# Expert biases of a mixture-of-experts loop: three of four sent to all partitions and added by VectorE

**Trace summary.** How to read it: one execution, slowest core, us unless ns; L and a number is a source line. 1 busy time by engine, 2 the same in 40 slices (tenths; PEclk the granted TensorE clock), 3 DMA queues, 4 the chain that set the end, 5 groups by cost and what they waited for, 6 DMA issues and landing times.

```text
span 2949.2 us, 41378 instructions
## 1 busy us (share of the span) xinstructions
PE 2878.5 (98%) x14988; PEld 2301.8 (78%) x14988; DVE 2014.6 (68%) x2262; ACT 1602.4 (54%) x1749; POOL 549.8 (19%) x479
## 2 busy tenths in 40 slices
PE   8999999998999999999999899999999999999999
PEld 4687888765788888877777688888888888888887
DVE  8551233578621236836763699999999999999998
ACT  5242223336522224434532577777777777777775
POOL 1002100013112100003100132322222222222231
PEclk9899999998999999999999999999999999999999
DMA  8322322221032232110022699999999999999995
GB/s 350 145 100 93 120 88 86 90 74 44 26 132 86 100 114 93 58 72 1 1 86 86 220 413 384 381 384 388 386 386 386 387 386 385 381 385 382 382 382 221
DMA packets 88924, 638.87 MB, mean 217 GB/s; under 512 B 10449, under 2 KB 11665, under 8 KB 26097
## 3 DMA queue, kind: packets, MB, share of 16 engines
q1 hardware_dynamic: 78592, 599.97, 52.0%
q0 software_dynamic: 9936, 36.75, 4.6%
q10 hardware_dynamic: 288, 0.65, 0.1%
HBM read 611.28 MB, written 26.05 MB: 216 GB/s over the span
## 4 chain that ended last, share of the span: by engine, by line
PE 51%; DVE 3%; POOL 1%; issue 1%; ACT 0%; SPq 0%; DMA 0%; DVEq 0%; ACTq 0%
PE banks L263 15%; PE banks L265 15%; PE banks L264 15%; PE banks L2177 1%; PE banks L3355 1%; PE banks L3215 1%; PE banks L3337 1%; PE banks L2166 1%; DVE stat L2319 1%; PE banks L2193 1%; DVE arena_rounded L3234 1%; DVE arena L2332 0%; POOL arena L2373 0%; PE banks L3321 0%; DMA arena_rounded<-bias_dram 0%
## 5 line engine op out<-in xcount | busy, mean ns | idle before, releaser
L3234 DVE TENSOR_TENSOR arena_rounded<-arena,arena_rounded 128x2048 fp32r<-128x2048 f32 x420 | 950.7, 2285 | 89.2 <-ACT arena_rounded L3230 89.2
L3230 ACT ACTIVATE arena_rounded<-arena 128x2048 fp32r<-128x2048 f32 x420 | 801.8, 1918 | 207.5 <-PE banks L265 132.8
L263 PE MATMUL banks<-arena_rounded,operand_rounded 128*128 128x512 f32 (+1 forms) x2064 | 817.6, 396 | 3.3 <-DVE small_rounded L3526 1.3
L264 PE MATMUL banks<-arena_rounded,operand_rounded 128*128 128x512 f32 (+1 forms) x2064 | 801.9, 389 | 0.0
L265 PE MATMUL banks<-arena_rounded,operand_rounded 128*128 128x512 f32 (+1 forms) x1504 | 583.3, 388 | 0.0
L263 PEld LDWEIGHTS banks<-arena_rounded,operand_rounded 128*128 128x128 f32 x2064 | 387.9, 188 | 83.9 <-issue 4.5
L264 PEld LDWEIGHTS banks<-arena_rounded,operand_rounded 128*128 128x128 f32 x2064 | 388.3, 188 | 76.5 <-issue 1.0
L265 PEld LDWEIGHTS banks<-arena_rounded,operand_rounded 128*128 128x128 f32 x1504 | 282.5, 188 | 58.7
L263 PE MATMUL banks<-operand_rounded,arena_rounded 128*128 128x512 f32 (+2 forms) x712 | 267.5, 376 | 5.3 <-PE banks L265 5.2
L264 PE MATMUL banks<-arena_rounded,arena_rounded 128*128 128x512 f32 (+1 forms) x688 | 266.8, 388 | 0.0
L265 PE MATMUL banks<-operand_rounded,arena_rounded 128*128 128x512 f32 (+2 forms) x712 | 263.9, 371 | 0.0
(11 more groups left out here) (519 smaller groups left out, 3876.7 us busy)
## 6 DMA issues: line engine op xcount, KB each, us to landing
arena<-in_gate SPq DMA_DIRECT2D x140, 1024.0 KB, 7.7
arena<-in_up SPq DMA_DIRECT2D x140, 1024.0 KB, 7.8
arena<-in_down SPq DMA_DIRECT2D x140, 1024.0 KB, 5.8
arena<-in_dense SPq DMA_DIRECT2D x62, 2048.0 KB, 7.7
arena<-in_dense SPq DMA_DIRECT2D x6, 1024.0 KB, 5.6
small<-in_rows SPq DMA_DIRECT2D x7, 512.0 KB, 8.1
resid<-in_x SPq DMA_DIRECT2D x4, 512.0 KB, 8.2
expert_sums<-operand SPq DMA_DIRECT2D x4, 512.0 KB, 4.4
```

What stands on the lines that cost most here:

```text
L263: nc.tensor.matmul(out, left[0], right[0], start=start, stop=False)
L264: nc.tensor.matmul(out, left[0], right[1], start=False, stop=False)
L3230: nc.scalar.activation(high[q % NHI], raw[:, q, :], ACT.Copy).then_inc(high_ready, 1)
L3234: nc.vector.tensor_tensor(low[q], raw[:, q, :], high[q % NHI].bitcast(F32), ALU.subtract).then_inc(low_ready, 1)
```

**Timings so far.**

- time, median of 3 runs: 2948.45 us (2945.43 to 2949.97)
- span of the profiled execution: 2949.2 us
- busy: PE, DVE, ACT, POOL: 98%, 68%, 54%, 19%
- mean granted clock of TensorE: 0.991
- blocks (140 loads of `in_gate`, 4 a block): 35
- one block in the loop (305 of `take_low`, 12 a block, in 900 us): 35.4 us
- bias products of the loop (4 a block): 140, 387 ns each
- chain that ended last: PE 51%, DVE 3%, POOL 1%

**Task.**

```python
def expert_block(args):                      # 128 tokens of one expert
    xe, e = args
    gate = jnp.minimum(xe @ w_gate[e] + b_gate[e], SWIGLU_LIMIT)
    up = jnp.clip(xe @ w_up[e] + b_up[e], -SWIGLU_LIMIT, SWIGLU_LIMIT)
    act = (up + 1) * (gate * jax.nn.sigmoid(SWIGLU_ALPHA * gate))
    return act @ w_down[e] + b_down[e]
yb = lax.map(expert_block, (xb, block_e)).reshape(-1, h.shape[-1])
y = yb[dest] * sorted_w[:, None].astype(h.dtype)
return jax.ops.segment_sum(y, sorted_tok, num_segments=t)
```

**Patch.** The up biases (raised by one, as before) and the gate biases also go to DRAM unsplit, in rows. For each block two DMAs send the expert's row to all 128 partitions: the first half of the gate bias (512 columns) and the whole up bias (1024). TensorE keeps the bias product of gate half 1 alone. VectorE adds the other three, gate half 0 into the SBUF tile `gate` (`add_gate`), both up halves into `up` ahead of the clip, which now works in SBUF. The sigmoid of half 0 moves from piece 2 to piece 3 and reads SBUF, `gate(b, 0)` moves from piece 3 to piece 4.

```diff
--- before.py
+++ after.py
@@ -2684,6 +2684,8 @@
     e["spread"], e["spread_again"] = (e["spread_twice"][:, :, n * NE:(n + 1) * NE] for n in range(2))
     e["tokens_dram"] = k.nc.dram_tensor("tokens_dram", (S, D + NE), F32, kind="Internal").ap()
     e["bias_dram"] = k.nc.dram_tensor("bias_dram", (2, 3, NE, D), F32, kind="Internal").ap()
+    e["bias_rows_dram"] = k.nc.dram_tensor("bias_rows_dram", (2, NE, D), F32, kind="Internal").ap()
+    e["bias_wide"] = e["bias"].bitcast(F32)
     e["bias_in"] = k.nc.alloc_semaphore(name="expert_biases_in")
     e["in"] = [k.nc.alloc_semaphore(name=f"expert_weights_in_{n}") for n in range(PIECES)]
     return e
@@ -2748,6 +2750,9 @@
     def sync(sp):
         split_of = lambda h: e["bias_dram"][h].rearrange("r e (q c) -> (e q) r c", c=QD)
         of_role = lambda part: part.rearrange("p (r c) -> p r c", c=QD)
+        sp.wait_ge(bias_up, 1)
+        sp.dma_start(e["bias_rows_dram"].rearrange("r e (q c) -> (e q) r c", c=QD),
+                     of_role(e["bias_raw"][:, 0:2 * QD])).then_inc(bias_up, 16)
         sp.wait_ge(bias_high, 1)
         sp.dma_start(split_of(0), of_role(e["bias_high"].bitcast(F32))).then_inc(bias_out, 16)
         sp.wait_ge(bias_low, 1)
@@ -2766,6 +2771,7 @@
         for q in range(SOON, EARLY):
             load_expert_piece(k, e, sp, q, 0)
         sp.wait_ge(rows_out, 16 * (ST + 1))
+        sp.wait_ge(bias_up, 1 + 16)
 
     def bias_entry(act):
         act.wait_ge(bias_up, 1)
@@ -2961,6 +2967,7 @@
         nc.gpsimd.memset(e["bias"][3 * NE:, D:2 * D].bitcast(F32), 0.0).then_inc(bias_zero, 1)
         pool.wait_ge(bias_high, 1)
         pool.wait_ge(bias_zero, 1)
+        pool.wait_ge(bias_up, 1 + 16)
         nc.gpsimd.tensor_tensor(e["bias_low"], e["bias_raw"], e["bias_high"].bitcast(F32), ALU.subtract).then_inc(bias_low, 1)
         pool.wait_ge(fed["added"], ST)
         pool.wait_ge(bias_low, 1)
@@ -3181,6 +3188,7 @@
      added) = (k.sem(f"last_{n}") for n in names)
     names = ("biased", "biases_act", "biases_dve", "sums_out", "turned", "high_ready")
     biased, biases_act, biases_dve, sums_out, first_turned, first_high = (k.sem(f"first_{n}") for n in names)
+    wide_in, up_added, gate_added = (k.sem(f"bias_{n}") for n in ("wide_in", "up_added", "gate_added"))
     sums_in = [k.sem(f"last_sums_in_{t}") for t in range(ST)]
 
     GATE_TOP = LIMIT / (1.0 + math.exp(-ALPHA * LIMIT))
@@ -3203,6 +3211,12 @@
     def block_number(engine, turn):
         return nc.s_assert_within(engine.snap(turn), 0, NBLK - 2,
                                   skip_runtime_bounds_check_because="only turns below the last block come here")
+
+    up_wide = e["bias_wide"][:, D:2 * D]
+
+    def load_wide(engine, expert):
+        engine.dma_start(e["bias_wide"][:, 0:NB], e["bias_rows_dram"][0, expert, 0:NB].partition_broadcast(P)).then_inc(wide_in, 16)
+        engine.dma_start(up_wide, e["bias_rows_dram"][1, expert].partition_broadcast(P)).then_inc(wide_in, 16)
 
     def gather_rows(pool):
         pool.indirect_dma_start(e["x_rows"], None, e["tokens_dram"],
@@ -3252,6 +3266,10 @@
 
                         sp.wait_ge(used, PIECES * b + (q + 2 - PIECES))
                         load_expert_piece(k, e, sp, q, expert)
+                        if q == 8:
+                            sp.wait_ge(up_added, 2 * b)
+                            sp.wait_ge(gate_added, b)
+                            load_wide(sp, expert)
             sp.wait_ge(last_staged, 4)
             for t in range(ST):
                 sp.dma_start(sums[:, t, :], k.sums_dram[t * P:(t + 1) * P, :]).then_inc(sums_in[t], 16)
@@ -3347,9 +3365,10 @@
                 for j in range(4):
                     d = 4 * (q % 2) + j
                     x = [t[:, d * P:(d + 1) * P] for t in (e["x_high"], e["x_low"])]
-                    i = exact_product(nc, k.psum[:, r, :], x, (w[0][:, j, :], w[1][:, j, :]), start=(d == 0), stop=False)
-                if q % 2 == 1:
-                    if q == 1:
+                    i = exact_product(nc, k.psum[:, r, :], x, (w[0][:, j, :], w[1][:, j, :]), start=(d == 0),
+                                      stop=(d == DT - 1 and r != 2))
+                if q % 2 == 1 and r == 2:
+                    if q == 5:
                         pe.wait_ge(chosen, b + 1)
                     at = (r % 2) * D + (r // 2) * NB
                     i = nc.tensor.matmul(k.psum[:, r, :], e["choice"], e["bias"][:, at:at + NB], start=False, stop=True)
@@ -3437,6 +3456,8 @@
             for t in range(ST):
                 act.wait_ge(biased, 2 * t + 1)
                 nc.scalar.activation(half(first_rows[t], 0), k.psum[:, first_bank(0, t), :], ACT.Copy).then_inc(biases_act, 1)
+            act.wait_ge(biased, 2 * ST)
+            load_wide(act, 0)
             act.wait_ge(first_turned, 1)
             nc.scalar.activation(half(e["x_high"], 0), half(x_banks, 0), ACT.Copy).then_inc(first_high, 1)
             act.wait_ge(x_turned, 1)
@@ -3446,15 +3467,19 @@
             act.wait_ge(sums_out, 16 * ST)
 
             def open_gate(b, h):
-                act.wait_ge(used, during(b, 4 * h + 2))
-                nc.scalar.activation(half(e["open"], h), k.psum[:, 2 * h, :], ACT.Sigmoid, scale=ALPHA).then_inc(opened, 1)
+                if h == 0:
+                    act.wait_ge(gate_added, b + 1)
+                else:
+                    act.wait_ge(used, during(b, 6))
+                gate = half(e["gate"], 0) if h == 0 else k.psum[:, 2, :]
+                nc.scalar.activation(half(e["open"], h), gate, ACT.Sigmoid, scale=ALPHA).then_inc(opened, 1)
 
             def take_hidden_high(b, h):
                 act.wait_ge(hidden_turned, 2 * b + h + 1)
                 nc.scalar.activation(half(e["hidden_high"], h), k.psum[:, 2 * h, :], ACT.Copy).then_inc(hidden_high_ready, 1)
 
             def of_piece(b, q, ahead):
-                if q == 2:
+                if q == 3:
                     open_gate(b, 0)
                 if q == 6:
                     open_gate(b, 1)
@@ -3507,15 +3532,22 @@
                 take_low(dve, 0, q)
             dve.wait_ge(sums_out, 16 * ST)
 
+            def add_gate(b):
+                dve.wait_ge(used, during(b, 2))
+                dve.wait_ge(wide_in, 32 * b + 32)
+                V.tensor_tensor(half(e["gate"], 0), k.psum[:, 0, :], e["bias_wide"][:, 0:NB], ALU.add).then_inc(gate_added, 1)
+
             def gate(b, h):
                 dve.wait_ge(opened, 2 * b + h + 1)
-                V.scalar_tensor_tensor(out=half(e["gate"], h), in0=k.psum[:, 2 * h, :], scalar=LIMIT, in1=half(e["open"], h),
+                V.scalar_tensor_tensor(out=half(e["gate"], h), in0=half(e["gate"], 0) if h == 0 else k.psum[:, 2, :], scalar=LIMIT, in1=half(e["open"], h),
                                        op0=ALU.min, op1=ALU.mult).then_inc(gated, 1)
 
             def hide(b, h):
 
                 dve.wait_ge(used, during(b, 4 * h + 4))
-                V.tensor_scalar(half(e["up"], h), k.psum[:, 2 * h + 1, :], 1.0 + LIMIT, 1.0 - LIMIT, ALU.min, ALU.max).then_inc(clipped, 1)
+                V.tensor_tensor(half(e["up"], h), k.psum[:, 2 * h + 1, :], half(up_wide, h), ALU.add).then_inc(up_added, 1)
+                dve.wait_ge(up_added, 2 * b + h + 1)
+                V.tensor_scalar(half(e["up"], h), half(e["up"], h), 1.0 + LIMIT, 1.0 - LIMIT, ALU.min, ALU.max).then_inc(clipped, 1)
                 dve.wait_ge(gated, 2 * b + h + 1)
                 dve.wait_ge(clipped, 2 * b + h + 1)
                 V.scalar_tensor_tensor(out=half(e["gate"], h), in0=half(e["gate"], h), scalar=GATE_TOP, in1=half(e["up"], h),
@@ -3526,9 +3558,10 @@
                 V.tensor_tensor(half(e["hidden_low"], h), k.psum[:, 2 * h, :], half(e["hidden_high"], h).bitcast(F32), ALU.subtract).then_inc(hidden_split, 1)
 
             def of_piece(b, q, ahead):
-                if q == 3:
+                if q == 2:
+                    add_gate(b)
+                if q == 4:
                     gate(b, 0)
-                if q == 4:
                     hide(b, 0)
                 if q == 7:
                     gate(b, 1)
```

**Outcome.** Change in run time: +1.0%.

The changed kernel takes 2977.84 us, the median of 4 runs (2976.01 to 2985.18), against 2949.21 us for the kernel before in the same comparison: 1.0104 times the time, with a 95% interval of 1.0087 to 1.0122. It is 29 us slower, and the time lies above the predicted range. The profiled execution spans 2976.9 us (before 2949.2).

The account below looks back on a forecast made before the run. TensorE was taken to set the pace: 0.68 us less a block, 24 us in all, alone gives 2925 us. Waits of 0.1 to 0.5 us a block leave 12 to 17 us saved: 2934 us, range 2924 to 2954.

Parts of the forecast that it names:

- TensorE's saving: Expert loop: three bias products of 0.22 us leave TensorE, 0.68 us a block, 24 us in all; alone 2925 us.
- The sizes of the new operations: VectorE in each block: three additions of about 0.68 us; the clip about 0.4 us from SBUF against 0.68.
- That leaves VectorE at 34.3 us in a block of 34.7: it fits, barely.: Expert loop: VectorE's 32.7 us of work a block rises to 34.3, within the 34.7 us block.
- the transposes of the second hidden half: In each block: 0.53 us of slack, chain about 0.5 us longer, TensorE 0.23 sooner; it waits 0.1 to 0.5 us.
- my strongest rival: Broadcasts add 0.79 MB a block; if DMA is full, 2.05 us more a block, about 3020 us; slower overall 0.16.

**Why the prediction was wrong.**

**The main cause: a ring of waits through VectorE, 36.09 us around, where TensorE's own work is 34.87.** The ring goes from TensorE's end of a block over ScalarE, which copies the block's result y and rounds the next block's piece 3 (3.11 us), through VectorE's work in its order up to the low part of the second hidden half (27.01 us), to TensorE's last two pieces (5.97 us). Each block loses 0.61 us against the kernel before (36.09 against 35.48), 20.0 of the 27.7 us between the two profiled spans; another 9.9 us are lost just ahead of it, of which a routing that happened to start 3.7 us earlier hides a part. With the three additions left out, and the clip, the sigmoid and the gate product reading PSUM as before, the kernel took 2948.57 us instead of 2977.84; with only the addition to gate half 0 left out, 2957.84. With no work taken away, but ScalarE rounding the next block's piece 3 before its copies of y, it took 2961.56.

**TensorE's saving was right, the time that it should give was not.** I put it at 0.68 us a block from 35.4, and at 2925 us if nothing else counted. With the additions and the broadcasts of the later blocks left out a block took 34.87 us, 0.61 less than before, but the kernel took 2934.27 us, only 11 less than the kernel before beside it (2945.51): 33 blocks save 20 us, and 8.0 us are lost between the start of the routing and the first block. That this is also the number I predicted is chance, since that kernel leaves out the additions.

**The sizes of the new operations were right.** Additions 0.68 us, the clip 0.427 us in SBUF against 0.68 from PSUM, VectorE's sum 34.3 us a block. The Trainium skill, "VectorE: DVE Perf Modes", section "Mode 2×_2P — use both read ports for one tensor", says that a float32 operation with one tensor and scalars runs at the doubled rate where source and destination are in SBUF; the trace agrees, with 427 ns against 682 ns from PSUM.

**The step that failed: "That leaves VectorE at 34.3 us in a block of 34.7: it fits, barely."** A sum over the block counts all of VectorE's idle time as time that new work can fill. Most of it can't be filled. At the start of each block VectorE has nothing to do until ScalarE has copied y and rounded piece 3 (idle 1.34 us in the changed kernel, 1.55 in the one before), and that piece is released by TensorE's end of the block before. What counts is the stretch between: from piece 3 to the low part of the second hidden half VectorE had 25.26 us of work and 0.93 of idle time, and got 1.43 us more work (three additions, two handoffs, less the shorter clips). It swallowed 0.61 us of idle time and 0.21 us of slack, and the rest, 0.61 us, fell on TensorE.

**The wait was looked for at one place.** I named the transposes of the second hidden half and gave them 0.1 to 0.5 us. Laid beside a block of the kernel with neither additions nor broadcasts, where TensorE never stops, they come 0.46 us later in the changed kernel, inside that range. But the same backlog of VectorE delays TensorE twice more: by 0.59 us at piece 8, for the low part of the first hidden half, and by 0.16 us at piece 10, for that of the second. Together that is 1.21 of the 1.22 us between 34.87 and 36.09, twice what TensorE saved.

**The transfers, my strongest rival, were mis-sized.** I gave the 0.79 MB a block 2.05 us, from the DMA share of 1.01, in case that share meant full, and nothing in my forecast. Taking the broadcasts of later blocks out of the changed kernel gained nothing (2982.48 us, 36.10 us a block). But I was wrong to let them cost nothing as well: where TensorE would set the pace, they make a block 35.33 instead of 34.87 us, at 407 GB/s. So with the additions left out and the broadcasts sent, the change still didn't win: that kernel took 2948.57 us, 1.0004 times the time before. The Trainium skill, "DMA: Bandwidth & Descriptors", section "Where 436 GB/s comes from", puts the ceiling of the ports into SBUF at 435 GB/s; the 407 held here, with gathers and scattered additions among the loads, is below it, and no run here isolates that ceiling. The same section says that between HBM and SBUF the side of HBM binds first, at about 358 GB/s; this one core held 407, so here the measurement decides against that figure.

**A cost ahead of the loop was left out of the sum.** Between the start of the routing and the first block's `take_x_low` the changed kernel loses 9.9 us. 5.6 of them are the routing's: the new store of the bias rows stands in SyncE's queue behind six weight pieces of 1 MB, lands 15.2 us after its issue, and GpSimd waits for it. GpSimd's delayed operations then fall beside VectorE's small ones and hold them (1.82 and 1.62 us instead of 0.17), which is 3.2 of the 5.6 us. With the store issued early from ScalarE's queue the routing fell from 21.53 to 16.98 us, while the whole time (2976.25 us) moved by less than runs vary. Another 2.6 us is a longer wait for the stores of the first sums (ScalarE goes on 18.2 instead of 15.6 us after the last cast); the first broadcasts are issued just ahead of those stores, 0.79 MB or 1.9 us at 407 GB/s, which is argued and was not tested. The last 1.7 us stay open.

**What to carry to other kernels.**

When work is moved to an engine that isn't the bottleneck, don't compare its sum with the block: find the last point at which it waits for something that the bottleneck releases, follow its in-order work from there to where the bottleneck takes the result, and compare the added time with the slack at that point plus the idle time inside the stretch. Taking work off the busiest engine makes every such slack smaller too. And ask of each new transfer what stands ahead of it in its queue and which engine waits for its tile; a small store behind megabytes of prefetch is a long one (here 256 KB took 15.2 us). A delayed operation of GpSimd can cost VectorE's time too, if it falls beside VectorE's work.

**What the runs showed of the hardware.**

- The DMA share doesn't tell a full set of queues from one with room. In 2000 to 2200 us it is 1.01 at 383 GB/s (before), 1.01 at 390 (neither additions nor broadcasts), 1.02 at 403 (changed) and 1.02 at 406 (without the additions), where a backlog grew. The time from issue to landing tells them apart: 5.5, 6.0, 8.0 and 19.0 us for a piece of down weights.
- GpSimd and VectorE hold each other up. GpSimd's copy that spreads the expert's choice over 128 columns took 2.01 us in the kernel before and 0.29 us in the changed one, with the same operation and size. In the kernel before it starts under a low part of VectorE, which reads two SBUF tiles, and ends 0.15 to 0.16 us after it, in all 34 blocks (one block, the two engines in turn):

```profile
2212.80 2.28 DVE L3234 TENSOR_TENSOR arena_rounded<-arena,arena_rounded 128x2048 fp32r<-128x2048 f32 x1
...
2213.22 2.01 POOL L3293 CAST arena_rounded<-const 128x128 fp32r x1 [9.96 <-PE banks L3355]
```

  In the changed kernel it falls beside a VectorE operation that reads one of its two tensors from PSUM, and isn't held:

```profile
2225.94 0.68 DVE L3558 TENSOR_TENSOR small_rounded<-banks,operand_rounded 128x512 fp32r<-128x512 f32 x1
...
2226.54 0.68 DVE L3542 SCALAR_TENSOR_TENSOR operand<-banks,operand 128x512 f32<-128x512 f32 x1
...
2226.56 0.29 POOL L3311 CAST arena_rounded<-const 128x128 fp32r x1 [8.84 <-PE banks L265]
```

  In the routing it goes the other way: VectorE's 0.17 us operations last 1.82 and 1.62 us beside GpSimd's. GpSimd's copy is on no chain that sets a block's time; VectorE's operations in the routing are.
